# A convolutional decoder layer on 8 cores: sample tokens laid out in phases with the prompt, finer waits for stored results, a new order of the taps and the LayerNorm work

### Which function is being tuned?

```python
def layer(x, hist_a, hist_b, ...):           # D_MODEL 1024, GROUP_W 512, K_A 3, K_B 31, D_FF 2816
    h = rmsnorm(x, g_mix)
    z = h @ w_in
    b_gate, c_gate, v, glu_val, glu_gate = split(z, 5)
    conv_a, new_a = causal_dwconv(c_gate * v, hist_a, conv_a_w)      # 3 taps
    y_a = b_gate * conv_a
    u_b = glu_val * sigmoid(glu_gate)
    conv_b, new_b = causal_dwconv(u_b, hist_b, conv_b_w)             # 31 taps
    y_b = silu(layernorm(conv_b + conv_b_bias, ln_b_g, ln_b_b))
    x = x + concat(y_a, y_b) @ w_out
    h2 = rmsnorm(x, g_ffn)
    x = x + (silu(h2 @ w_gate) * (h2 @ w_up)) @ w_down
    return x, new_a, new_b
# for prompts (history zero) and for samples (history given); then y = rmsnorm(x, g_final)
```

### What was edited?

- In group 1 the sample tokens lie in the four phases like the prompt: 256 tokens a phase, of which 32 are samples. One DMA a quarter slab moves both, for u (4 a slab instead of 8) and for the conv's result (4 a slab instead of 12). The new sample values are copied on inside `U4`, so the conv in group 1 reads 416 columns instead of 384. The taps of the short conv treat samples by phase.
- Who writes into memory of `X` waits for the stores of the blocks that lie there, not for all six. SyncE issues the last two stores between the moves of the slabs.
- In group 1 the GLU units go by slab after block 0.
- The short conv's taps of slab 1 come behind the conv weights of slabs 1 to 3 on VectorE.
- The LayerNorm's and the gates' order on VectorE, and the place of the last sum of squares of `n2` on TensorE, differ.

```diff
-    (288, 224, 128, [(0, 384), (384, 768), (768, 1024)]),
+    (288, 224, NEW, [(0, 384), (384, 768), (768, 1024)]),
 ]
-UCOLS = max(HIST + N + (NSEQ_S * SCOL if Ts else 0) for _, N, Ts, _ in GROUPS)
+UCOLS = max(HIST + N + (S + NSEQ_S * SCOL if S else 0) for _, N, S, _ in GROUPS)
...
-def glu_units():
-    return [(j, bi) for bi in range(NB) for j in range(4)]
+def glu_units(g):
+    if g == 0:
+        return [(j, bi) for bi in range(NB) for j in range(4)]
+    return [(j, 0) for j in range(4)] + [(j, bi) for j in range(4) for bi in range(1, NB)]
...
+        U_END = NU4 * 4 * UCOLS
+        CVO_END = U_END + 2 * 4 * NMAX
+        CW_END = CVO_END + NM * 128
+        U4 = cbuf[:, 0:U_END].rearrange("r (s q n) -> r s q n", s=NU4, q=4)
+        cvo = cbuf[:, U_END:CVO_END].rearrange("r (s q n) -> r s q n", s=2, q=4)
...
-                cols = N + HIST + NSEQ_S * SCOL - HIST if Ts else N
+                N, S = GROUPS[g][1:3]
+                cols = N + S + NSEQ_S * SCOL if S else N
...
-                        if hf == 0 and i == 0:
+                        if hf == 0 and i == 1:
...
-                    result_stored(w, after, g)
+                    result_stored(w, after, g, U_END, CVO_END)
                 for q in range(4):
                     w.wait_ge(*after("conv", g, j, q))
                     k = bank_of["conv", g, j, q]
                     bias = pc(P_CBB + 4 * j + q)
-                    if Ts:
-                        e.activation(cvos[:, j % 2, q, :].rearrange("r (k s) -> r k s", s=NSEQ_S),
-                                     ps[:, k, HIST + N:HIST + N + NSEQ_S * SCOL].rearrange("r (s k) -> r k s", k=SCOL)[:, 0:2, :],
+                    if S:
+                        e.activation(cvo[:, j % 2, q, N:N + S].rearrange("r (k s) -> r k s", s=NSEQ_S),
+                                     ps[:, k, HIST + N + S:HIST + N + S + NSEQ_S * SCOL].rearrange("r (s k) -> r k s", k=SCOL)[:, 0:2, :],
                                      AF.Identity, bias=bias, scale=1.0).then_inc(
                             sem["conv_out"], hit("conv_out", ("convouts", g, j, q)))
...
+                e.tensor_tensor(cbT[:, j, n0:n1], ps[:, k, 0:n1 - n0], tmp[:, t, 0:n1 - n0], ALU.mult).then_inc(
+                    sem["u_done"], hit("u_done", ("u", g, j, bi), ("val_free", g, j, bi)))
...
-                w.wait_ge(*after("usm_in", g, j))
+                N, S = GROUPS[g][1:3]
+                w.wait_ge(*after("u4_in", g, j))
                 w.wait_ge(*after("shist_in", g, j))
-                new = U4[:, u4_slot(j), :, HIST + N:HIST + N + NSEQ_S * SCOL].rearrange("r q (s k) -> r q k s", k=SCOL)[:, :, HIST:SCOL, :]
-                e.tensor_copy(new, usm[:, j, :].rearrange("r (q k s) -> r q k s", q=4, k=2)).then_inc(
+                of = U4[:, u4_slot(j), :, HIST + N:HIST + N + S]
+                new = U4[:, u4_slot(j), :, HIST + N + S:HIST + N + S + NSEQ_S * SCOL].rearrange("r q (s k) -> r q k s", k=SCOL)[:, :, HIST:SCOL, :]
+                e.tensor_copy(new, of.rearrange("r q (k s) -> r q k s", k=TS // P)).then_inc(
                     sem["usnew_done"], hit("usnew_done", ("usnew", g, j)))
...
+            def short_conv(g, j):
+                N, S = GROUPS[g][1:3]
+                W = N + S
                 w.wait_ge(*after("cv", g, j, NB - 1))
-                ca = caT[:, j, 0:Tp]
-                cap = ca.rearrange("c (p n) -> c p n", n=N)
-                cv = cvp[:, 0:Tp]
-                cvq = cv.rearrange("c (p n) -> c p n", n=N)
+                w.wait_ge(*after(*(("cvsave", g - 1, j) if g else ("cv0",))))
+                ca, cv = caT[:, j, 0:P * W], cvp[:, 0:P * W]
+                cap, cvq = ca.rearrange("c (p n) -> c p n", n=W), cv.rearrange("c (p n) -> c p n", n=W)
                 tap = lambda k: pc(P_CAW + j * 3 + k)
+                def add(out, k, of, event):
+                    e.scalar_tensor_tensor(out, of, tap(k), out, ALU.mult, ALU.add).then_inc(
+                        sem["ca_done"], hit("ca_done", (event, g, j)))
                 e.tensor_scalar(ca, cv, tap(2), None, ALU.mult).then_inc(
                     sem["ca_done"], hit("ca_done", ("ca2", g, j)))
                 w.wait_ge(*after("ca2", g, j))
-                e.scalar_tensor_tensor(ca[:, N:], cv[:, 0:3 * N], tap(1), ca[:, N:], ALU.mult, ALU.add).then_inc(
-                    sem["ca_done"], hit("ca_done", ("ca1", g, j)))
-                e.scalar_tensor_tensor(ca[:, 1:N], cv[:, 3 * N:Tp - 1], tap(1), ca[:, 1:N], ALU.mult, ALU.add).then_inc(
-                    sem["ca_done"], hit("ca_done", ("ca1h", g, j)))
-                e.scalar_tensor_tensor(ca[:, 0:1], cvh[:, j, 1:2], tap(1), ca[:, 0:1], ALU.mult, ALU.add).then_inc(
-                    sem["ca_done"], hit("ca_done", ("ca1e", g, j)))
+                add(ca[:, W:], 1, cv[:, 0:3 * W], "ca1")
+                add(cap[:, 0, 1:N], 1, cvq[:, 3, 0:N - 1], "ca1b")
+                add(cap[:, 0, 0:1], 1, cvh[:, j, 1:2], "ca1c")
+                if S:
+                    w.wait_ge(*after("hist_a_in"))
+                    add(cap[:, 0, N + NSEQ_S:W], 1, cvq[:, 3, N:N + NSEQ_S], "ca1d")
+                    add(cap[:, 0, N:N + NSEQ_S], 1, cvs[:, j, 1, :], "ca1e")
                 w.wait_ge(*after("ca1", g, j))
-                e.scalar_tensor_tensor(ca[:, 2 * N:], cv[:, 0:2 * N], tap(0), ca[:, 2 * N:], ALU.mult, ALU.add).then_inc(
-                    sem["ca_done"], hit("ca_done", ("ca0", g, j)))
-                w.wait_ge(*after("ca1e", g, j))
-                e.scalar_tensor_tensor(cap[:, 0:2, 1:N], cvq[:, 2:4, 0:N - 1], tap(0), cap[:, 0:2, 1:N], ALU.mult, ALU.add).then_inc(
-                    sem["ca_done"], hit("ca_done", ("ca0h", g, j)))
-                e.scalar_tensor_tensor(cap[:, 0:2, 0:1], cvh[:, j, :].rearrange("c (p o) -> c p o", o=1), tap(0), cap[:, 0:2, 0:1], ALU.mult, ALU.add).then_inc(
-                    sem["ca_done"], hit("ca_done", ("ca", g, j)))
-                w.wait_ge(*after("ca", g, j))
+                add(ca[:, 2 * W:], 0, cv[:, 0:2 * W], "ca0")
+                w.wait_ge(*after("ca1e" if S else "ca1c", g, j))
+                add(cap[:, 0:2, 1:N], 0, cvq[:, 2:4, 0:N - 1], "ca0b")
+                add(cap[:, 0:2, 0:1], 0, cvh[:, j, :].rearrange("c (p o) -> c p o", o=1), "ca0c")
+                if S:
+                    add(cap[:, 0:2, N + NSEQ_S:W], 0, cvq[:, 2:4, N:N + NSEQ_S], "ca0d")
+                    add(cap[:, 0:2, N:N + NSEQ_S], 0, cvs[:, j, :, :], "ca0e")
+                    e.tensor_copy(cvn[:, j, :, :], cvq[:, 2:4, N + NSEQ_S:W]).then_inc(sem["cvn_done"], hit("cvn_done", ("cvn", g, j)))
+                w.wait_ge(*after("ca0e" if S else "ca0c", g, j))
+                if S:
+                    w.wait_ge(*after("cvn", g, j))
                 e.tensor_copy(cvh[:, j, :].rearrange("c (p o) -> c p o", o=1), cvq[:, 2:4, N - 1:N]).then_inc(
                     sem["cvsave_done"], hit("cvsave_done", ("cvsave", g, j)))
...
-                    short_conv(g, j)
+                    short_conv_input(g, j)
+                    if j != 1:
+                        short_conv(g, j)
                     if j == 0:
                         build_conv_weights(g, 0, 3)
                         for cj in range(3):
                             place_history(g, cj)
-                        if Ts:
+                        if S:
                             place_new(g, 0)
                             place_new(g, 1)
                     if j == 1:
                         if not last_g:
                             save_history(g, 0)
-                        if Ts:
+                        if S:
                             place_new(g, 2)
                         for cj in range(1, 4):
                             for q in range(4):
                                 build_conv_weights(g, cj, q)
                             if cj == 1:
                                 place_history(g, 3)
-                                if Ts:
-                                    place_new(g, 3)
+                            if cj == 2 and S:
+                                place_new(g, 3)
+                        short_conv(g, 1)
...
-                for j in range(4):
+                ln_apply(g, 0, 0)
+                ln_var(g, 2)
+                for j in range(1, 4):
                     ln_apply(g, 0, j)
-                ln_var(g, 2)
                 for bi in range(NB):
                     gate_a(g, 2, bi)
+                for bi in range(NB):
                     ln_apply(g, 1, bi)
-                gate_a(g, 3, 0)
-                gate_a(g, 3, 1)
+                    gate_a(g, 3, bi)
                 ln_apply(g, 1, 3)
-                gate_a(g, 3, 2)
...
+        def u4_range(j):
+            return 4 * UCOLS * u4_slot(j), 4 * UCOLS * (u4_slot(j) + 1)
+        def result_stored(w, after, g, lo, hi):
+            for bi, (n0, n1) in enumerate(GROUPS[g - 1][3]):
+                half = 4 * (n1 - n0)
                 for h in range(2):
```

(116 more changed lines are left out.)

60 lines of the change are left out of this document (9 added, 51 removed).

### What did one profiled run look like?

The page is one execution under the profiler, slowest core; times in us unless marked ns, Lnnn a source line. Parts: engine busy times, 40 slices in busy tenths (PEclk is TensorE's granted clock), DMA queues, the critical chain, the costliest instruction groups (busy, mean ns, idle before and its releaser), DMA issues.

```text
span 907.7 us, 14224 instructions; the slowest of 8 cores (897.3 to 907.7 us)
## 1 busy us (share of the span) xinstructions
PE 832.9 (92%) x4920; PEld 824.0 (91%) x4920; DVE 377.8 (42%) x689; ACT 243.3 (27%) x491; POOL 134.0 (15%) x187
## 2 busy tenths in 40 slices
PE   3899997989999999999999769679899999999996
PEld 2798997989999999999998769679899999999995
DVE  2258587752212221122478364566712223222236
ACT  3522345531110011113563122255311100111222
POOL 1000002510000000001530100005300000000233
PEclk9999999999999999999999979799999999999999
DMA  9557395146324443338445962670544345443424
GB/s 237 177 157 242 93 286 137 55 132 185 105 99 128 131 165 130 103 110 260 165 139 189 312 153 64 178 225 1 186 145 147 118 120 191 139 140 126 139 95 175
DMA packets 44404, 138.02 MB, mean 152 GB/s; under 512 B 13984, under 2 KB 24864, under 8 KB 35232
## 3 DMA queue, kind: packets, MB, share of 16 engines
q0 software_dynamic: 17520, 99.88, 35.1%
q1 hardware_dynamic: 26528, 36.71, 13.6%
q10 hardware_dynamic: 288, 0.52, 0.2%
HBM read 118.88 MB, written 10.03 MB: 142 GB/s over the span
## 4 chain that ended last, share of the span: by engine, by line
PE 78%; DMA 8%; SPq 5%; DVE 4%; issue 3%; ACT 2%; POOL 1%; DVEq 0%; POOLq 0%; ACTq 0%
PE ps L326 70%; PE ps L361 3%; PE ps L345 3%; SPq L1105 2%; DMA wsl<-w 2%; DMA yT<-X 2%; DMA cbuf<-us 1%; DMA hT<-wd 1%; PE ps L316 1%; DMA xin<-xT 1%; SPq L1107 1%; DMA yfT<-cbuf 1%; DVE tmp L785 1%; ACT L448 1%; DVE X L650 1%
## 5 line engine op out<-in xcount | busy, mean ns | idle before, releaser
L326 PE MATMUL ps<-hT,wsl 128*128 128x384 f32 (+1 forms) x3072 | 519.8, 330 | 11.8 <-DMA wsl<-w 10.3
L326 PEld LDWEIGHTS ps<-hT,wsl 128*128 128x128 f32 x3072 | 515.7, 191 | 13.9 <-issue 13.7
L326 PE MATMUL ps<-yfT,wsl 128*128 128x384 f32 (+1 forms) x1176 | 201.5, 331 | 9.9 <-DVE yfT L795 9.9
L326 PEld LDWEIGHTS ps<-yfT,wsl 128*128 128x128 f32 x1176 | 199.0, 191 | 10.5 <-issue 10.5
L810 DVE TENSOR_TENSOR yfT<-ps,tmp 128x384 fp32r<-128x384 f32 (+1 forms) x132 | 70.6, 535 | 270.8 <-PE ps L326 264.6
L607 ACT ACTIVATE tmp<-ps 128x384 f32<-128x384 f32 (+1 forms) x132 | 62.6, 474 | 365.2 <-PE ps L326 365.1
L951 POOL DMA_DIRECT2D wsl<-w x71 | 38.5, 543 | 489.8 <-PE ps L326 479.5
L816 DVE TENSOR_TENSOR X<-X,ps 128x384 f32<-128x384 f32 (+1 forms) x96 | 50.4, 530 | 108.7 <-PE ps L326 82.8
L470 ACT ACTIVATE sq<-X 128x384 fp32r<-128x384 f32 (+1 forms) x96 | 47.2, 506 | 87.5 <-DVE X L816 51.4
L977 POOL TENSOR_TENSOR cvp<-cvp,sq 128x384 f32<-128x384 f32 (+1 forms) x48 | 48.9, 1025 | 28.7 <-ACT sq L470 27.5
L345 PE MATMUL ps<-cbuf,yfT 128*128 128x288 f32 (+1 forms) x216 | 38.5, 338 | 15.1 <-DVE cbuf L704 10.8
(11 more groups left out here) (61 smaller groups left out, 403.4 us busy)
## 6 DMA issues: line engine op xcount, KB each, us to landing
wsl<-w POOLq DMA_DIRECT2D x71, 1024.0 KB, 6.1
wsl<-wd POOLq DMA_DIRECT2D x28, 704.0 KB, 4.6
X<-xT SPq DMA_DIRECT2D x10, 768.0 KB, 11.2
xin<-xT SPq DMA_DIRECT2D x8, 768.0 KB, 14.9
yT<-X SPq DMA_DIRECT2D x6, 768.0 KB, 3.5
yT<-X SPq DMA_DIRECT2D x8, 384.0 KB, 2.4
hT<-wd POOLq DMA_DIRECT2D x4, 704.0 KB, 11.4
cbuf<-yfT SPq DMA_DIRECT2D x16, 144.0 KB, 10.0
```

Of the source, the lines that this page charges most:

```text
L326: mm = e.matmul(ps[:, k, 0:n1 - n0], wsl[:, n % NSLOT, (kc * mw + m) * 128:(kc * mw + m + 1) * 128], src(bi, kc), start=(kc == 0), stop=(k ...
```

### How long did it take before?

| | |
|---|---|
| median of 3 runs | 910.45 us (908.12 to 968.31) |
| profiled execution | 909.25 us, its slowest core's span 907.7 us |
| TensorE busy | 832.9 us, 92% of the span |
| VectorE, ScalarE, GpSimd busy | 377.8, 243.3, 134.0 us |
| granted TensorE clock, mean of the core | 0.973 |
| chain that ended last | PE 78%, DMA 8%, SyncE's queue 5%, VectorE 4%, issue 3% |
| PE busy in tenths, 40 slices | 3899997989999999999999769679899999999996 |

### What was predicted before the run?

The prediction took TensorE, busy 92% of the span, to bound the kernel. Its terms, 17 + 5 + 4 + 3 - 2 = 27 us less, gave 883 us, range 873 to 894.

### Faster or slower?

The edit saved 2.7% of the run time.

The kernel after takes 884.22 us median (883.68 to 886.24) where the kernel before takes 909.46 us on the same chip: ratio 0.9731, 95% interval 0.9706 to 0.9757, so 2.7% faster. Its profiled execution has a span of 882.1 us on the slowest core, against 907.7 us, and a granted clock of 0.98 on the mean. Medians here are of all runs; the ratios, and the times given without a ratio, leave out runs in which the cores of one die showed a lower clock and took longer.

What follows compares the result with a forecast made beforehand.

Steps and rivals of the forecast that it cites:

- main step: Group 1, before the conv: earlier moves of u take away most of TensorE's 10.8 us wait, leaving 2 to 3 us.
- the clock around it: Group 1, around the conv: 1 us more comes back from the clock.
- the new orders of work: Gates and LayerNorm order ahead of the output projection, 5 us; small waits for weights and sums of squares, 3 us.
- the fewer DMAs behind the conv: Group 1, after the conv: 16 issues instead of 48 remove the 8.5 us wait wholly; some 3 us of clock return.
- half of the waits of 5.2 and 4.7 us before the output projection go: Ahead of the output projection: the new order of gates and LayerNorm takes half of both waits, 5 us.
- small waits for weights and sums of squares: Small waits for weights and sums of squares: their removal gives 3 us.
- the wider conv costs 2 us: Group 1's conv: reading 416 columns instead of 384 costs an estimated 2 us over 144 matmuls, on TensorE's path.

### Why the time came out although its main step was wrong

The forecast was 883 us as a sum of 27 us less; the kernel takes 884.22 us, 2.7% less. That the total came out is luck. Some 9 us of the sum, the wait before group 1's conv and the clock around it, did not come at all, and the other terms gave more than was written down for them: the new orders of work 12.4 us instead of 8, the fewer DMAs behind the conv 12.9 us instead of 11.5.

**The main cause, as measured.** Two things carry the gain, about half each. First the order of work on VectorE (with the last sum of squares one unit later on TensorE): put alone on the old kernel, it gave a ratio of 0.9863, 12.4 us, with the waits for DMAs before and after group 1's conv left in place. Second the number of DMAs that bring the conv's result back in group 1, 16 instead of 48: with 48 again and all else as in the new kernel, the ratio is 0.9873 where the new kernel has 0.9731, 12.9 us. The two make up 25.3 us, and 2.69% of 907.7 us are 24.4 us; by the intervals of the ratios each of the two is known to about 4 us.

**Step: most of the 10.8 us before group 1's conv go, and 2 to 3 us are left.** Wrong. The wait grew to 19.7 us. The forecast took the last store of group 0's results to be issued as soon as its data were there, so that the last part of the conv's weights would be built by 513 us. But SyncE issues in order, and the change put that store behind the moves and the small state stores of slabs 0 and 1: data at 483.3 us, issue at 507.8 us, landing at 517.8 us. The DMA engines were at a share of about 1 there, and the issue of a single state store took 4.1 and 5.5 us instead of 0.6 us. TensorE reached the point before the conv 16.5 us earlier than in the old kernel, and the conv began only 7.6 us earlier (520.1 instead of 527.7 us). Even that needed no more than the orders: put alone on the old kernel, they had the conv begin at 519.1 us, after a wait of 11.7 us. So the layout, the finer waits and the early moves together brought the conv's start no further forward. With all six stores issued first, and everything that uses the memory of group 0's results waiting for all six as in the old kernel, the time was 882.69 us, the same as the new kernel's 884.22 us within the spread of the runs.

What an earlier conv can give was shown by issuing the six stores first and the state stores behind the moves: 873.67 us beside those 882.69 us on the same chip, 9.0 us. Issuing the stores first alone gave a ratio of 0.9725, which is nothing, because the next move then stood behind a state store whose issue took 9.6 us; both had to leave the front of the queue.

**Step: without that wait 1 us of clock comes back around the conv.** Wrong with it: the longer wait cost more clock. The granted clock stood at 0.51 of full speed, about the lower level of 1.2 GHz, while TensorE did nothing from 505 to 520 us, and the first 27 matmuls of the conv took 7.97 us where the next 27 took 5.27 us:

```profile
505.00:520.00 15.00, 0.00 (x0) 0.00 (x0) 2.08 (x7) 0.00 (x0) 0.00 (x0) 0.51 0.92 279
520.00:528.00 8.00, 7.91 (x28) 7.65 (x29) 3.98 (x6) 1.25 (x4) 0.00 (x0) 0.63 0.01 2
528.00:550.00 22.00, 22.00 (x118) 21.78 (x117) 18.32 (x25) 8.15 (x26) 0.75 (x1) 1.00 0.55 127
```

(stretch; busy time of TensorE's matmuls and weight loads, VectorE, ScalarE, GpSimd; granted clock, DMA share, GB/s.) In the old kernel the same 27 matmuls lost less, 6.76 us against 5.00 us. The Trainium skill, page "TensorE: Matmul & The Clock Gate", section "What's actually happening", says of an idle TensorE that the throttled 1.2 GHz is the default and that activity releases it. The trace agrees, with 0.51 idle and 1.00 from 528 us.

**Step: with 16 issues instead of 48 the 8.5 us after the conv go wholly, and 3 us of clock behind that wait come back.** Right in kind, and about right in size. The stage of the LayerNorm sums and the b units went from 30.2 to 19.1 us, 11.1 us, with the clock at 1.00 there, and the run with 48 issues brought back a wait of 8.6 us and a clock of 0.85.

**Step: half of the waits of 5.2 and 4.7 us before the output projection go, 5 us.** Too small. Both waits vanished, and the two output projections became 4.9 and 3.9 us shorter, 8.8 us together, even with new short waits for weight slabs (1.8 us in group 0) and for the sum of squares (2.4 us in group 1).

**Step: small waits for weights and sums of squares, 3 us.** Too small again: group 0's conv became 4.0 us shorter and the stretch of its FFN 2.7 us. With the short conv's taps of slab 1 ahead of the conv weights again and all else as in the new kernel, the ratio is 0.9789 instead of 0.9731, 5.3 us. The wait that this edit removes is 2.2 us, and the matmuls behind it were slower too (5.38 us instead of 3.75 us for 27 on the slowest core of the old kernel); the forecast priced no clock in group 0. All edits of order together were counted as 8 us and measured 12.4 us.

**Step: the wider conv costs 2 us.** Right in size: an undisturbed slab takes 6.8 us at 416 columns and 6.4 us at 384, 1.6 us over four slabs. It does not show in the sum, as the conv lost two waits for weights, 1.8 us.

**What was not isolated.** Group 1's GLU with the first c/v units became 4.7 us shorter. The wait of 2.9 us for a weight slab is gone there; it still stood, as 3.1 us, with the order edits alone. The slab by slab order of the GLU units lets GpSimd issue the first of those loads at 472.0 us instead of 492.1 us, which fits. It can hardly have gained anything here, as TensorE then waited longer for the conv. It may even have cost: with these loads of 1 MB under way at the same time, the six stores of group 0's results took 13.8 us to land (median), where with the order edits alone on the old kernel they took 3.6 us. No run changed this order alone.

### What carries over to other kernels?

A DMA that the critical path waits for must be near the front of its issuing queue when its data are ready: before moving transfers earlier, list what will stand ahead of them and behind them, and put stores that the critical path does not wait for last. Count issues: 32 issues of 0.6 us each, on a queue that follows the work closely, were worth 12.9 us here. A short wait of TensorE can be worth more than its length, for the clock behind it; edits of order that remove waits of 2 to 5 us in both groups were half of this gain. And time won ahead of a wait that something else ends is not won: TensorE reached the conv 16.5 us earlier and began it 7.6 us earlier.

### What did the runs show of the hardware?

The issue of a move or a state store on SyncE took 0.5 to 0.7 us as a rule, and that of a 768 KB store 0.33 us. They took 4.1, 5.5 and 9.6 us (state stores) and 4.0 and 4.4 us (768 KB stores) while the DMA engines were at a share of about 1 and earlier transfers of the queue were under way. The length did not belong to one kind of transfer: with the state stores behind the moves, the twelve moves took 15.8 us to issue (later four took 2.5 us) and another state store, of 16 KB, took 7.6 us. Nor did a full share suffice: with the six stores issued first, those of 480 to 485 us took 0.33 to 0.35 us each at a share of 1.05. That the queue was full later on is a reading of this; no run measured its depth.

Small stores took as long to land as large ones in that stretch (470 to 521 us of the kernel after; count, KB each, median us to landing):

```profile
yT<-X SPq DMA_DIRECT2D x6, 768.0 KB, 13.8
cbuf<-yfT SPq DMA_DIRECT2D x12, 128.0 KB, 12.7
...
us_out<-yfT SPq DMA_DIRECT2D x3, 64.0 KB, 13.7
nbp_out<-yfT SPq DMA_DIRECT2D x3, 16.0 KB, 14.1
```

The Trainium skill, page "DMA: Bandwidth & Descriptors", section "Specifications", gives 512 B as the least transfer for line rate; the pieces of `us_out` are 128 B and those of `nbp_out` 32 B. Their size does not explain these landing times, since the large transfers waited as long beside them. In the kernel before, from 530 to 585 us at a DMA share of 0.44, two `nbp_out` in the same pieces of 32 B landed in 2.2 us.

After a wait of 2.2 us the clock did not always fall. On some cores the 27 matmuls behind it took about 4.0 us and on others 5.2 to 5.4 us, in the old kernel and in the new one with the taps put back, where 27 without a wait took 3.75 us. On the slowest core of each, the granted clock from 86 to 93 us was 0.76 in the first and 1.00 in the second.
